# Softmax weights transposed by DMA, the conv shuffle through DRAM, and new orders in the first, gate and norm stages

## The diff under test

The weights of a unit are transposed by one DMA from SBUF to SBUF (`att_d`, on SyncE's queue), and VectorE multiplies the result by the two masks out of SBUF, one product in place; the eight TensorE transposes of a unit and their PSUM bank go, and that bank joins the GLU's. `att_t` and `att_o` come one tick later. The shuffle writes a chunk to a DRAM buffer once and reads the shifted copies with four DMAs; the tap blocks (`diag`) are built by VectorE after the third tick of a chunk instead of before it. In the norm stage the conv gate uses eight banks instead of four, and the norm of chunks runs earlier. In the first stage the first tile of x is loaded ahead of the constants, and some steps change places. The last transposes of q are issued behind the first gate products.

```diff
 SEQ_A: ... "SQ.5 QT.0 B.4 QR.1" -> "SQ.5 B.4 QT.0 QE.0 QR.1"; QT.1, QT.2 moved back; "KT.6 KE.6 KT.7 KE.7" taken off its end
-SEQ_B = "K2.8 K3.8 KT.8 KE.8"
+SEQ_B = ("KT.6 KE.6 KT.7 KE.7 K2.8 K3.8", "KT.8 KE.8")
...
+                p1_load(0, 1, 0, bufs)
                 cx.dma('sp', grow.ap[0:1, :], gpre_d[0:1, :], s_gpre, W=[grow], nowait=True)
...
-                for n in range(3):
+                for n in (1, 2):
                     p1_load(0, order[n], n, bufs)
...
-                    cx.dma('pool', kvh[h].ap, wv(w_in, 1024, 256, 8 * h, 8), sem, R=[bufs[0][1]], W=[kvh[h]])
+                    cx.dma('pool', kvh[h].ap, wv(w_in, 1024, 256, 8 * h, 8), sem, R=[bufs[0][0]], W=[kvh[h]])
...
-                if s == 0 and j == 1:
-                    play(SEQ_B)
+                if s == 0 and j < 3:
+                    play(SEQ_B[j - 1])
                 later(lambda j=j, b_=b_: q_b(1, j, b_))
-            drain()
             wga[1] = wload(w_in, 1792)
...   (in the gate loop, after each activation)
+                    drain()
...
-            rot["list"] = [0, 1]
+            rot["list"] = [0, 1, 3]
...
+            def conv_store(c):
+                cx.dma('sp', scr[c % 2], hglu[c % 2].ap, s_ss[c % 2], R=[hglu[c % 2]], W=[scr_t[c % 2]])
+
             def conv_shuffle(c):
-                hg = hglu[c % 2]
-                for g in range(4):
-                    for i in range(4):
-                        cx.dma('sp', rs.ap[32 * i:32 * (i + 1), g, 0:HW - i], hg.ap[32 * g:32 * (g + 1), i:HW],
-                               s_rs, R=[hg], W=[rs], group=True)
+                for i in range(4):
+                    cx.dma('sp', rs.ap[32 * i:32 * (i + 1), :, 0:HW - i],
+                           scr[c % 2].rearrange("(g p) n -> p g n", p=32)[:, :, i:HW], s_rs, R=[scr_t[c % 2]], W=[rs], group=True)
...
+            def att_d(ui):
+                pu, pc = pn[ui % 2], ptc[ui % 2]
+                cx.dma('sp', pc.ap, pu.ap.rearrange("p h k -> p (h k)"), s_pt[ui % 2], R=[pu], W=[pc], transpose=True)
+
             def att_t(ui):
-                pu = pn[ui % 2]
-                for h in range(8):
-                    cx.op('pe', lambda e, h=h: e.transpose(
-                        out=bank_bf[TB][:, h * 128:(h + 1) * 128], in_=pu.ap[:, h, :], identity=ident_bf),
-                        R=[pu, idn], W=[BK[TB]])
-                for i, m in ((0, mprev_bf), (1, mcur_bf)):
-                    cx.op('dve', lambda e, i=i, m=m: e.tensor_tensor(
-                        out=ptb[i].ap, in0=bank_bf[TB].rearrange("p (h q) -> p h q", q=128),
-                        in1=m.unsqueeze(1).broadcast_to([128, 8, 128]), op=ALU.mult),
-                        R=[BK[TB], cst_bf], W=[ptb[i]])
+                pc = ptc[ui % 2]
+                for o_, m in ((ptb, mprev_bf), (pc, mcur_bf)):
+                    cx.op('dve', lambda e, o_=o_, m=m: e.tensor_tensor(
+                        out=o_.ap, in0=pc.ap, in1=m.unsqueeze(1).broadcast_to([128, 8, 128]), op=ALU.mult),
+                        R=[pc, cst_bf], W=[o_])
...
-                for lag_, f in ((5, att_o), (4, att_t), (2, att_n), (0, att_s)):
+                for lag_, f in ((6, att_o), (5, att_t), (2, att_n), (0, att_s)):
                     if (n - lag_) >= 0 and (n - lag_) % 2 == 0 and (n - lag_) // 2 < 16:
                         f((n - lag_) // 2)
+                        if f == att_n and n % 4 == 2:
+                            att_d((n - lag_) // 2)
...   (end of a chunk)
                 glu_fin(c)
+                conv_store(c)
                 tick()
+                make_diag(c)
                 if c > 0:
                     conv_taps(c - 1, 0)
                     conv_taps(c - 1, 1)
                 conv_shuffle(c)
+                tick()
+                att_d(2 * c + 1)
...   (the x copy to the output follows; its tick moved up)
             gconv(2)
+            tick()
...
+            rot["list"] = list(range(8))
             for c in range(3, 8):
                 gconv(c)
...
-                if c == 3:
-                    ln_chunk(2)
-                    ln_chunk(3)
-                else:
-                    if c < 8:
-                        ln_chunk(c)
+                for c_ in ((2, 3), (4, 5), (6,), (7,), ())[c - 3]:
+                    ln_chunk(c_)
```

More of the change, by code:

```diff
@@ L257 @@
 K1.0 K1.1 K2.0 B.3 Ea.3 K1.2 QA.0 K2.1 Eb.3 K2.2 QA.1 K3.0 K3.1 K3.2 KT.0 KT.1 KE.0 KT.2 QA.2 KE.1
-KE.2 QA.3 KV.3 QB.0 K1.3 SQ.4 QB.1 QF.0 K2.3 QR.0 N.4 QB.2 QF.1 SQ.5 QT.0 B.4 QR.1 QF.2 K3.3 QB.3
-Eb.4 Ea.4 N.5 QR.2 QT.1 QE.0 KT.3 QA.4 QE.1 KE.3 SQ.6 QF.3 QT.2 B.5 QR.3 QB.4 Eb.5 Ea.5 N.6 QE.2
+KE.2 QA.3 KV.3 QB.0 K1.3 SQ.4 QB.1 QF.0 K2.3 QR.0 N.4 QB.2 QF.1 SQ.5 B.4 QT.0 QE.0 QR.1 QF.2 K3.3
+QB.3 Eb.4 Ea.4 N.5 QR.2 KT.3 QA.4 QT.1 QE.1 KE.3 SQ.6 QF.3 B.5 QT.2 QR.3 QB.4 Eb.5 Ea.5 N.6 QE.2
 QT.3 SQ.7 QA.5 QF.4 B.6 QR.4 QE.3 N.7 QB.5 Ea.6 SQ.8 QT.4 Eb.6 B.7 QF.5 QA.6 Ea.7 QR.5 Eb.7 N.8 QE.4
 QB.6 QT.5 QF.6 QE.5 B.8 QR.6 QA.7 Ea.8 Eb.8 QT.6 QE.6 QB.7 KV.4 QF.7 QR.7 KV.5 K1.4 K2.4 K3.4 QT.7
-KV.6 QE.7 K1.5 K2.5 KT.4 K3.5 KE.4 KV.7 K1.6 K2.6 KT.5 K1.7 KE.5 KV.8 K3.6 K2.7 K3.7 KT.6 K1.8 KE.6
-KT.7 KE.7
+KV.6 QE.7 K1.5 K2.5 KT.4 K3.5 KE.4 KV.7 K1.6 K2.6 KT.5 K1.7 KE.5 KV.8 K3.6 K2.7 K3.7 K1.8
 """
-SEQ_B = "K2.8 K3.8 KT.8 KE.8"
+SEQ_B = ("KT.6 KE.6 KT.7 KE.7 K2.8 K3.8", "KT.8 KE.8")
 def build_program():
@@ L294, in build_program @@
         O_AT = O_CV + 17920
-        ARENA = O_AT + 24576
+        ARENA = O_AT + 26624
         arena = cx.sb("arena", [128, ARENA], U8)
@@ L386, in build_program @@
         s_x4 = cx.dsem("xr4")
+        s_ss = [cx.dsem("ss%d" % i) for i in range(2)]
+        scr = nc.dram_tensor("scr", [2, 128, HW], BF16, kind="Internal").ap()
+        scr_t = [T("scr%d" % i) for i in range(2)]
+        s_pt = [cx.dsem("pt%d" % i) for i in range(2)]
         s_rs = cx.dsem("rs")
@@ L914, in superblock @@
             pn = [mk(O_AT + 8192 + i * 2048, [8, 128], BF16) for i in range(2)]
-            ptb = [mk(O_AT + 12288 + i * 2048, [8, 128], BF16) for i in range(2)]
+            ptb = mk(O_AT + 12288, [8, 128], BF16)
+            ptc = [mk(O_AT + o_, [8, 128], BF16) for o_ in (14336, 24576)]
             ub = [mk(O_AT + 16384 + i * 2048, [512], F32) for i in range(2)]
@@ L976, in glu_fin, with make_diag @@
                     cx.op('pool', lambda e: e.tensor_copy(out=hg.ap[:, 0:32], in_=tail.ap[:, c, :]), R=[tail], W=[hg])
+            def make_diag(c):
                 dg = diag[c % 2]
@@ L1016, in conv_taps @@
                           R=[sb_, qss], W=[qss])
-            OB, TB = 2, 3
+            OB = 2
             SBK = [BK[i] for i in range(4, 8)]
@@ L1071, in att_n @@
                     R=[eu, st["rden"]], W=[pu])
+            def att_d(ui):
+                pu, pc = pn[ui % 2], ptc[ui % 2]
+                cx.dma('sp', pc.ap, pu.ap.rearrange("p h k -> p (h k)"), s_pt[ui % 2], R=[pu], W=[pc], transpose=True)
             def att_t(ui):
-                pu = pn[ui % 2]
-                for h in range(8):
-                    cx.op('pe', lambda e, h=h: e.transpose(
-                        out=bank_bf[TB][:, h * 128:(h + 1) * 128], in_=pu.ap[:, h, :], identity=ident_bf),
-                        R=[pu, idn], W=[BK[TB]])
-                for i, m in ((0, mprev_bf), (1, mcur_bf)):
-                    cx.op('dve', lambda e, i=i, m=m: e.tensor_tensor(
-                        out=ptb[i].ap, in0=bank_bf[TB].rearrange("p (h q) -> p h q", q=128),
-                        in1=m.unsqueeze(1).broadcast_to([128, 8, 128]), op=ALU.mult),
-                        R=[BK[TB], cst_bf], W=[ptb[i]])
+                pc = ptc[ui % 2]
[3 more added lines that the diff above has]
+                        R=[pc, cst_bf], W=[o_])
             def att_o(ui):
                 g, j = units[ui]
+                pp = (ptb, ptc[ui % 2])
                 for kb in range(2):
@@ L1093, in att_o @@
                                 out=bank[OB][32 * q4:32 * q4 + 32, :], lhsT=V.ap[:, kt, g, 32 * dq:32 * dq + 32],
-                                rhs=ptb[kb].ap[:, 4 * eh:4 * eh + 4, :].rearrange("p h q -> p (h q)"),
+                                rhs=pp[kb].ap[:, 4 * eh:4 * eh + 4, :].rearrange("p h q -> p (h q)"),
                                 start=(kb == 0), stop=(kb == 1), tile_position=(0, 32 * q4)),
-                                R=[V_t[kt], ptb[kb]], W=[BK[OB]])
+                                R=[V_t[kt], pp[kb]], W=[BK[OB]])
                 cx.op('dve', lambda e: e.tensor_tensor(
@@ L1142, in superblock @@
                            group=True)
-                tick()
             def gconv(c):
@@ L1166, in superblock @@
             rot["list"] = [0, 1, 2, 3]
-            assert tk["n"] >= 36
             if s + 1 < NSUP:
@@ L1179, in superblock @@
             gconv(2)
+            tick()
+            assert tk["n"] >= 37
             for t2 in range(2):
```

## What the kernel has to compute

```python
def reference(x, positions, pre_norm_g, w_in, b_in, sinks, w_dw, b_dw, ...):
    h = rms_norm(x, pre_norm_g)                        # x (1, 16384, 2048)
    p = h @ w_in + b_in                                # 5376 columns
    q, k, v, g_attn, glu_val, glu_gate, g_conv = split(p)
    q, k = partial_rope(q), partial_rope(k)            # 16 query heads, 2 kv heads, 64 dims
    attn = sliding_window_attention(q, k, v, sinks) * silu(g_attn)   # window 128
    c = glu_val * sigmoid(glu_gate)
    c = depthwise_causal_conv(c, w_dw, 31 taps) + b_dw
    c = silu(layer_norm(c)) @ w_pw + b_pw
    y = concat([attn, c * silu(g_conv)]) @ w_out + b_out
    return x + rms_norm(y, post_norm_g)
```

## Baseline

| What | before |
|---|---|
| time, median of 3 runs | 1096.62 us (1094.29 to 1097.99) |
| the profiled execution: its time | 1096.66 us |
| the profiled execution: span of the slowest core | 1095.1 us (cores 1081.7 to 1095.1) |
| TensorE matmuls busy | 1033.6 us, 94% of the span, 7002 instructions |
| VectorE busy | 526.3 us, 48% |
| ScalarE busy | 414.1 us, 38% |
| GpSimd busy | 211.2 us, 19% |
| TensorE in the chain that ended last | 70% |
| DMA and SyncE's queue in that chain | 9% and 8% |
| granted TensorE clock of that core, mean | 0.991 |

### One profiled run, no edit

One profiled execution on the slowest core, in us unless ns is written; L12 is line 12 of the kernel. 1 busy time (PEld: TensorE's weight loads), 2 busy tenths in 40 slices (PEclk: granted clock), 3 DMA queues, 4 the chain that ended last, 5 costly groups with the idle time before them and its releaser, 6 DMA issues.

```text
span 1095.1 us, 18077 instructions; the slowest of 8 cores (1081.7 to 1095.1 us)
## 1 busy us (share of the span) xinstructions
PE 1033.6 (94%) x7002; PEld 552.5 (50%) x7002; DVE 526.3 (48%) x921; ACT 414.1 (38%) x1015; POOL 211.2 (19%) x216
## 2 busy tenths in 40 slices
PE   5998999999999999999999999989999999999997
PEld 3884444555555444445544644456555644444443
DVE  5554201556556275356645640046676627433434
ACT  5341223465554444044411212264656544402111
POOL 1340000235434410000000000013454441000000
PEclk9999999999999999999999999999999999999999
DMA  8944434355566589968499313356455747992435
GB/s 217 275 97 71 78 57 77 99 118 132 128 133 164 137 201 158 213 184 208 85 158 174 77 28 59 72 112 158 118 134 135 192 96 183 174 171 39 83 75 113
DMA packets 26678, 141.94 MB, mean 130 GB/s; under 512 B 6001, under 2 KB 6385, under 8 KB 16241
## 3 DMA queue, kind: packets, MB, share of 16 engines
q0 software_dynamic: 8928, 80.74, 42.6%
q1 hardware_dynamic: 17666, 60.04, 17.2%
HBM read 171.72 MB, written 32.51 MB: 186 GB/s over the span
## 4 chain that ended last, share of the span: by engine, by line
PE 70%; DMA 9%; SPq 8%; DVE 6%; ACT 4%; issue 2%; POOL 1%; ACTq 0%; DVEq 0%; POOLq 0%
PE psum L1271 19%; PE psum L902 10%; PE psum L1150 10%; SPq L152 8%; DMA arena<-arena 6%; PE psum L664 5%; PE psum L1240 5%; PE psum L996 4%; PE psum L955 3%; PE psum L945 3%; ACT arena L1055 2%; PE psum L660 2%; DMA arena<-w_in 2%; PE psum L1309 1%; PE psum L622 1%
## 5 line engine op out<-in xcount | busy, mean ns | idle before, releaser
L1271 PE MATMUL psum<-arena 128*128 128x512 bf16 x960 | 208.8, 379 | 0.0
L1271 PEld LDWEIGHTS psum<-arena 128*128 128x128 bf16 x960 | 93.6, 98 | 111.4
L955 PE MATMUL psum<-arena 128*128 128x352 bf16 (+1 forms) x768 | 120.7, 310 | 3.5 <-ACT arena L958 3.5
L945 PE MATMUL psum<-arena 128*128 128x352 bf16 (+1 forms) x768 | 122.9, 314 | 0.0
L1055 ACT ACTIVATE arena<-psum,arena 128x128 f32<-128x128 f32 x256 | 94.1, 368 | 61.4 <-DVE arena L1045 43.3
L1150 PE MATMUL psum<-arena 128*128 128x512 bf16 x512 | 112.2, 379 | 3.6 <-ACT arena L1154 3.0
L902 PE MATMUL psum<-arena 128*128 128x512 bf16 x512 | 112.5, 383 | 0.0
L955 PEld LDWEIGHTS psum<-arena 128*128 128x128 bf16 x768 | 74.7, 98 | 42.9 <-issue 5.7
L945 PEld LDWEIGHTS psum<-arena 128*128 128x128 bf16 x768 | 71.9, 98 | 46.8 <-issue 12.7
L1034 DVE COPY_PREDICATED psum<-arena,psum 128x1024 f32<-128x1024 uint16 x32 | 38.7, 1208 | 116.1 <-PE psum L1028 116.1
L1069 POOL TENSOR_TENSOR arena<-arena 128x1024 bf16<-128x1024 f32 x32 | 60.6, 1893 | 140.3 <-DVE arena L1068 140.3
(11 more groups left out here) (148 smaller groups left out, 1287.8 us busy)
## 6 DMA issues: line engine op xcount, KB each, us to landing
arena<-w_in POOLq DMA_DIRECT2D x12, 2048.0 KB, 15.2
arena<-x_ext SPq DMA_DIRECT2D x18, 1024.0 KB, 11.0
arena<-w_in POOLq DMA_DIRECT2D x15, 1024.0 KB, 11.3
out<-arena POOLq DMA_DIRECT2D x15, 1024.0 KB, 8.7
arena<-w_out POOLq DMA_DIRECT2D x6, 2048.0 KB, 19.6
arena<-arena SPq DMA_DIRECT2D x64, 66.0 KB, 2.0
arena<-arena SPq DMA_DIRECT2D x64, 65.9 KB, 2.0
arena<-arena SPq DMA_DIRECT2D x64, 65.9 KB, 2.0
```

The source lines that it names most:

```text
L945: cx.op('pe', lambda e, k=k: e.matmul(out=bank[bv][:, 0:n], lhsT=wbuf.ap[:, k, o:o + 128], rhs=xv[:, k, st:st + n], start=(k == 0), stop=( ...
L955: cx.op('pe', lambda e, k=k: e.matmul(out=bank[bg][:, 0:n], lhsT=wbuf.ap[:, k, o + 128:o + 256], rhs=xv[:, k, st:st + n], start=(k == 0), ...
L1271: cx.op('pe', lambda e, k=k: e.matmul(out=bank[b], lhsT=MIX.ap[:, k, j * 128:(j + 1) * 128], rhs=wo[n][k][0].ap[:, wo[n][k][1], :], start= ...
```

## Timing with the edit

The edit saved 2.5% of the run time.

The changed kernel takes 1069.1 us (median), against 1097.3 us for the kernel before in the same comparison: a ratio of 0.975 with a 95% interval of 0.972 to 0.978, about 28 us less.

What follows compares the result with a forecast made beforehand. The prediction took TensorE, busy for 94% of the span, to bound the kernel. Its terms were 19.7 + 10 + 7 + 1 = 38 us, less 4 us for reappearing waits, giving 1062 us, range 1045 to 1084.

Steps and rivals of the forecast that it cites:

- The main cause: Mixed stages of attention and convolution: the 256 transposes of the softmax weights, 19.7 us of TensorE, all go.
- That the saving of TensorE's 19.7 us comes by itself: Mixed stages: the removed softmax-weight transposes were counted in full, 19.7 us, as the largest term of the sum.
- That the shuffle's wait is worth 10 us: Conv shuffle: four issues cost about 2.5 us instead of 12, so TensorE's 10.3 us wait should go, about 10 us.
- That the mask products stay as they are and VectorE has room: First mixed stage: mask multiplications stay on VectorE, without PSUM as a source; VectorE is busy only 105 us there.
- That 7 us of short waits go: Waits for the GLU's banks (3.5 us) and rope's results ahead of q's transposes (5.9 us): 7 of 9.4 us counted.
- That the earlier first tile gives 1 us: Start of the kernel: loading the first tile earlier was counted as 1 us.
- That 4 us reappear behind the exponentials: Taken off the sum: 4 us, because removed waits partly reappear behind ScalarE's exponentials.
- That the transposes may hold up the queue, to about 1,150 us: Rival: DMA transposes share the shuffle's queue; a chunk takes 27 us instead of 23, kernel about 1,150 us; slower 0.08.

## Looking back

### Why the prediction was right, and which of its terms were not

The forecast was 1062 us in a range of 1045 to 1084, and faster; measured were 1069.1 us. The time and the side were right. The main cause is the one that was named, but it could act only with other parts of the change, and two steps of the sum were wrong.

**The main cause.** The 256 transposes of softmax weights, 19.7 us of TensorE's records, left it for the DMA queue. In the two mixed stages of attention and convolution TensorE was busy for some 96% of the time, so that its own work set most of their length, and this work became 15.0 us less. The table gives both mixed stages together, in the mean of the eight cores, in us; idle is the length less TensorE's busy time.

| Kernel | length | TensorE busy | idle | time of the kernel |
|---|---|---|---|---|
| before | 347.0 | 332.6 | 14.4 | 1097.3 |
| before, only the transposes moved | 354.9 | 321.9 | 33.0 | 1103.1 |
| before, only the shuffle through DRAM | 344.1 | 332.3 | 11.8 | 1092.6 |
| changed, tap blocks built ahead of the masks | 350.3 | 322.1 | 28.3 | 1090.5 |
| changed, shuffle back in SBUF | 344.2 | 319.9 | 24.3 | 1085.1 |
| changed, two GLU banks instead of three | 334.2 | 318.4 | 15.8 | 1073.4 |
| changed | 329.1 | 317.6 | 11.5 | 1069.1 |

The mixed stages became 18 us shorter, of the 25 us by which the mean span of the cores fell. Of these 18 us, 15.0 are TensorE's busy time and 2.9 its idle time. That came out only because three other parts of the change kept waits from growing: the shuffle's way through DRAM, the third GLU bank, and the tap blocks built behind the masks. With the transposes alone moved, TensorE's busy time fell too, but its idle time rose by more, the mixed stages grew by 7.9 us, and the kernel became 0.5% slower. Taking one of the three parts out of the changed kernel lengthened the two mixed stages by 21.2 us (tap blocks), 15.1 us (shuffle) and 5.1 us (GLU banks; here the interval of the kernel's time overlaps the changed kernel's). These add to 41 us, more than twice the gain: they are not shares of it but conditions for it.

**That the saving of TensorE's 19.7 us comes by itself.** This step failed as it was put: moved alone, the transposes gained nothing, and with all parts TensorE's busy time in the mixed stages fell by 15.0 us, not 19.7, as its other products have longer records. The runs are read best as several loops in a chunk, of which the longest sets its length: TensorE's work (most chunks took 20.0 to 20.9 us after the change, and 21.5 us with the transposes on TensorE and the shuffle through DRAM), the shuffle's (some 23 us in a chunk where TensorE waited for it), and the loop from the masks over the product with V, the scores and the exponentials back to the GLU's banks (most chunks took 22.0 to 22.5 us with the tap blocks ahead of the masks). The last loop is argued from the waits; its length was not measured by itself. Taking 1.2 us a chunk off one loop shows nothing while another is as long. That TensorE's work had to fall too was not run by itself, since the transposes hold the bank that the GLU was given, but the table shows it: the kernel with only the shuffle through DRAM idles as little as the changed one (11.8 and 11.5 us), and of the 15.0 us between the two, 14.7 are TensorE's busy time.

**That the shuffle's wait is worth 10 us.** This term was read from the slowest core and taken for all. That core waited 10.3 us for it, two others 8.2 and 3.1 us, and the other five 0.7 us or less. By itself the way through DRAM was worth 0.4% (1092.6 us), and some 3 us of the two mixed stages in the mean. In the changed kernel, where chunks are shorter, the same part is worth 16 us (1085.1 to 1069.1). So its size depends on what else is there: too large by itself, too small in the changed kernel.

**That the mask products stay as they are and VectorE has room.** VectorE was busy for 105 of 182 us, but what mattered was its order. The masks came one tick later, behind the 1.22 us in which VectorE builds a chunk's tap blocks; the change put the blocks behind the masks. Without that TensorE waits 21.0 us for the masks, and the whole change brings 0.5% instead of 2.5%. The prediction did not mention this part of the diff. The masks did not become cheaper without PSUM either: 691 ns in the median (mean 747) against 681 (mean 684), on the slowest core of each kernel:

```profile
L1080 DVE TENSOR_TENSOR arena<-psum,arena 128x1024 bf16<-128x1024 bf16 x64 | 41.1, 684 | 25.7 <-PE psum L1076 25.5
```

```profile
L1088 DVE TENSOR_TENSOR arena<-arena 128x1024 bf16<-128x1024 bf16 x64 | 47.8, 747 | 1.1
```

The first is before, the second after. The Trainium skill, "VectorE: DVE Perf Modes", section "The perf-mode tier table (the rule you actually need)", gives a two-tensor product in bfloat16 twice the rate out of SBUF that it has with a PSUM operand; this trace disagrees, with 681 ns out of PSUM and 691 ns out of SBUF for 1,024 elements, and the measurement decides.

**That 7 us of short waits go.** About right. The wait ahead of q's transposes fell from 5.9 to 1.7 us, and the GLU's bank wait of 3.5 us went: 7.7 us. The stages of norm and pointwise product became 5.4 us shorter besides, which the sum does not name; no run takes their part out by itself.

**That the earlier first tile gives 1 us.** It gave nothing on the cores that set the time. The first square of x began at 7.6 instead of 9.2 us (core 0), but the loads of weights, which now wait only for that tile and before for the second one, began at 8.2 instead of 13.2 us, and the fourth tile was squared at 28.6 instead of 23.4 us; later, on the slowest core, TensorE waited 3.8 us for the weights of q's second half, which GpSimd asked for at 75.6 instead of 67.1 us (core 0). In the execution profiled, odd cores reached the gate near 118 us and even ones at 125.5 to 127.2; before, all did between 119 and 125.5, and the mean, 122.2 us, is the same. That the earlier weight loads held up the later tiles is argued from these times, not shown. With the old first stage in the changed kernel the time was 1068.2 us, no difference that the runs can tell.

**That 4 us reappear behind the exponentials.** The waits behind them rose by 1.5 us (3.9 to 5.4); 4.3 us came back behind the masks, 5.8 us in all.

**That the transposes may hold up the queue, to about 1,150 us.** This rival did not come true: a transpose lands 6.6 us after its issue, its masks begin 11 to 15 us after it, and the shuffle's store and last load land in 3.1 and 6.9 us, 10 us together where the rival put 13. Its sum was off as well: 4 us more in each of 16 chunks are 64 us, which gives about 1,160 us.

**What was luck.** The sum put some 29 us into the mixed stages (19.7 + 10 + 3.5, less 4). They gave 18 us in the mean of the cores, and 24 us from the slowest core before to the slowest after, which had the long wait for the shuffle; 5.4 us came from stages that the sum does not name. That the total came within 7 us of the forecast is in part luck.

### What to carry to other kernels

Where several loops of a stage are nearly as long as one another (here 20 to 23 us in a chunk), work taken off the busiest engine shows only when the others are shortened too: time each loop by itself, and do not add the terms. Read a wait on all cores before it is counted; the slowest core's own page shows its misfortune as well as the kernel's. When an operation moves to another tick, look at what stands ahead of it on its engine: 1.22 us of work in each of 16 chunks, for which nobody waited, lengthened the two stages by 21 us in one order more than in the other.

### What the runs showed of the hardware

A VectorE operation on 8 elements per partition that mostly takes 168 ns (L1056, median of 32) took 1.82 us in nine of the 32, each time when GpSimd ran its multiplication of 1,024 elements beside it. On VectorE and on GpSimd in the changed kernel:

```profile
252.48 1.82 DVE L1056 TENSOR_TENSOR arena<-arena 128x8 f32<-128x8 f32 x1
```

```profile
252.38 1.90 POOL L1077 TENSOR_TENSOR arena<-arena 128x1024 bf16<-128x1024 f32 x1
```

The two ran over the same 1.9 us. The Trainium skill, "GPSIMD Engine Reference", section "1. Specifications", says that GpSimd shares its SBUF interfaces with VectorE and contends with VectorE instructions that have two SBUF inputs; the trace agrees, with 1.82 us beside 168 ns. Four of the 64 mask products on the same core were lengthened too (up to 1.645 us, median 691 ns), beside GpSimd's additions of 512 elements, which took 1.7 us there instead of 1.27. Before, when the mask products read PSUM, many ran beside the same additions and none was lengthened (at most 692 ns).

The DMA transposes are many small pieces: with them alone moved, packets under 512 bytes rose from 6,001 to 39,793 in the page of the slowest core, for 32 transposes of 256 KB. In the whole change they were 36,977, as the shuffle's own fell (with only the shuffle through DRAM, 6,001 became 3,185). The mean share of the DMA engines in the first mixed stage rose from 0.56 to 0.80 with the whole change, and no wait of TensorE is put down to a transpose; VectorE waited for one once, 0.2 to 0.5 us, on three of the eight cores.
